# A second group of negative maxima turned inside the attention pairs, and a statistic placed ahead of a modulation sum

## The edit

Two places of the program are written in another order.

At the start of attention, the second group's transposes leave the end of the gate loop and stand one chunk each behind the values of pairs 0, 1 and 2, all in bank 7 (free until head 1); ScalarE stores the chunks behind the Exps of pairs 1, 2 and 3. The scores' banks are shifted by one pair, so that pair 0 needs neither the units' banks nor the gates'. Head 1 waits for the stores, since it writes bank 7. VectorE makes the second group's negative maxima right after its last unit. ScalarE runs an Exp of one column after the last gate, whose result is not used.

Between output product and MLP, the last modulation sum goes behind the statistic of x1 (its result in bank 7), and VectorE adds `modulation(5)` after h. Three weight splits of VectorE move ahead of its wait for the root of the y2 statistic. ScalarE's added `high.upto` line stands at the end of one turn of its loop for what stood at the start of the next.

```diff
-    ada_cols = lambda i: ps[:, (7, 6, 0, 1, 2, 3)[i], 320 + KD * i:320 + KD * (i + 1)]
+    ada_cols = lambda i: ps[:, (7, 6, 0, 1, 2, 7)[i], 320 + KD * i:320 + KD * (i + 1)]
...
-        neg_max_store(1, range(2))
+        act.activation(root[:], eps[:], ACT.Exp)
...
-            b = 2 * (g % PB)
+            b = 2 * ((g + 1) % PB)
             act.activation(p[:, g % PF], ps[:, b:b + 2, 0:T], ACT.Exp, scale=HD ** -0.5).then_inc(s_exp, 1)
-            if g == 0:
-                neg_max_store(1, range(2, 3))
+            if 1 <= g <= 3:
+                neg_max_store(1, (g - 1,))
...
             act.activation(y2_sq[:, o, :], ps[:, 4 + o % 2, 0:T], ACT.Square).then_inc(s_y2q, 1)
+            high.upto(W_O + o + AHEAD + (o < KD - 1))
...
-    NEG_BANKS = ((2, 3, 2), (6, 7, 6))
+    NEG_BANKS = ((2, 3, 2), (7, 7, 7))
...
-                if u == 2 * TILES - 1:
-                    neg_max(0)
+                if (u + 1) % (2 * TILES) == 0:
+                    neg_max(u // (2 * TILES))
             low.upto(W_G + j + AHEAD)
-        neg_max(1)
...
-        low.upto(W_UP)
+        low.upto(W_UP + AHEAD - 1)
...
-        for i in (3, 4, 5):
+        for i in (3, 4):
             modulation(i)
...
         h_low(KD - 1)
+        modulation(5)
...
-                if b == 2:
-                    pe.wait_ge(s_nmq, 3 * g + 1)
+                if g or b == 2:
+                    pe.wait_ge(s_nmq, 3 + b if g else 1)
...
-        pe.wait_ge(s_mx, UNITS)
-
-        turn_neg_max(1, range(2))
...
-            elif g == 0:
+            elif g == 2:
                 pe.wait_ge(s_gs, 2 * KD)
+            elif g == 1:
+                pe.wait_ge(s_mx, UNITS)
+            else:
                 pe.wait_ge(s_nmq, 3)
...
-                keys, bank = slice((2 * jj + t) * P, (2 * jj + t + 1) * P), ps[:, 2 * (g % PB) + t, 0:T]
+                keys, bank = slice((2 * jj + t) * P, (2 * jj + t + 1) * P), ps[:, 2 * ((g + 1) % PB) + t, 0:T]
...
             if g == 0:
+                pe.wait_ge(s_v, NPAIR)
+            elif jj == 0 and h == 1:
                 pe.wait_ge(s_nmq, 2 * 3)
-                pe.wait_ge(s_v, NPAIR)
-            elif jj == 0 and h >= 2:
+            elif jj == 0:
                 pe.wait_ge(s_rec, h - 1)
...
-        scores(0)
-        scores(1)
-        turn_neg_max(1, range(2, 3))
-        scores(2)
+        for g in range(PB):
+            scores(g)
         for g in range(PAIRS):
             if g + PB < PAIRS:
                 scores(g + PB)
             values(g)
+            if g < 3:
+                turn_neg_max(1, (g,))
...
-        for i in range(2, PARTS):
+        for i in range(2, PARTS - 1):
             ada_sums(i)
         pe.wait_ge(s_std2, 1)
         for k in range(KD):
             pe.wait_ge(s_x1q, k // 2 + 1)
             statistic(stat_bank, y2_sq, k, s_st3)
+        ada_sums(PARTS - 1)
```

## What the kernel has to compute

```python
h = rms_norm(x, mix_pre_g) * (1 + scale1) + shift1        # six modulation vectors from c @ w_ada + b_ada
z = h @ w_in                                              # q, k, v, Fourier input, two gates
q, k = rope(rms_norm(q)), rope(rms_norm(k))               # 8 query heads, 2 key heads, head dim 64
y_attn = softmax(q @ k.T * HEAD_DIM ** -0.5) @ v @ w_attn_branch
y_four = fft2(f).real @ w_fourier_branch
y = (sigmoid(g_a) * y_attn + sigmoid(g_f) * y_four) @ w_out
x = x + gate1 * rms_norm(y, mix_post_g)
h = rms_norm(x, ffn_pre_g) * (1 + scale2) + shift2
u = depthwise_conv(h @ w_up)                              # width 3, halves a and b
y = (gelu(a) * b) @ w_down
x = x + gate2 * rms_norm(y, ffn_post_g)
```

## Where the time went without the edit

| | us |
|---|---|
| runs shown | 665.46, 667.30, 716.05 |
| median | 667.3 |
| profiled execution | 670.28 |
| its slowest core (4), first to last instruction | 668.7 |
| the other cores | 656.4 to 663.7 |
| TensorE busy | 586.9 (88%) |
| VectorE busy | 421.6 (63%) |
| ScalarE busy | 330.2 (49%) |

### Profiler output for the unedited kernel

One profiled execution on the slowest core, in us unless ns is written; L12 is line 12 of the kernel. 1 busy time (PEld: TensorE's weight loads), 2 busy tenths in 40 slices (PEclk: granted clock), 3 DMA queues, 4 the chain that ended last, 5 costly groups with the idle time before them and its releaser, 6 DMA issues.

```text
span 668.7 us, 10024 instructions; the slowest of 8 cores (656.4 to 668.7 us)
## 1 busy us (share of the span) xinstructions
PE 586.9 (88%) x4066; PEld 555.0 (83%) x4066; DVE 421.6 (63%) x627; ACT 330.2 (49%) x583; POOL 62.6 (9%) x33
## 2 busy tenths in 40 slices
PE   0599479889979889979999999997899999999993
PEld 0389478776978888869999998996899999999992
DVE  1559463573897289873674577066698888874324
ACT  5654453453465652345544425433666666674420
POOL 0005420000001233211010012200000000000000
PEclk9998658777878799989999999978999999999997
DMA  8994881160650163263656234420555555555521
GB/s 257 286 301 152 266 282 42 35 218 0 198 181 32 64 217 99 98 213 132 220 179 200 64 127 158 158 63 1 189 189 181 179 178 189 186 178 172 182 72 63
DMA packets 28559, 103.63 MB, mean 155 GB/s; under 512 B 3937, under 2 KB 4706, under 8 KB 27106
## 3 DMA queue, kind: packets, MB, share of 16 engines
q1 hardware_dynamic: 28514, 103.00, 47.3%
HBM read 101.94 MB, written 1.05 MB: 154 GB/s over the span
## 4 chain that ended last, share of the span: by engine, by line
PE 68%; DVE 12%; DMA 8%; ACT 7%; issue 3%; SPq 1%; DVEq 0%; ACTq 0%
PE ps L85 16%; PE ps L86 16%; PE ps L87 16%; PE ps L1305 8%; DMA x_pair<-in_x_pairs 5%; PE ps L1100 2%; PE ps L1290 2%; PE ps L1291 2%; DMA w_st<-in_w_stream 2%; PE ps L1239 2%; DMA xt_st<-in_x_t 2%; PE ps L1110 2%; ACT w_hi L318 1%; DVE xt_lo L824 1%; DVE ada_acc L726 1%
## 5 line engine op out<-in xcount | busy, mean ns | idle before, releaser
L321 DVE TENSOR_TENSOR w_lo<-w_st,w_hi 128x1024 fp32r<-128x1024 f32 x90 | 114.2, 1279 | 64.2 <-ACT w_hi L318 64.0
L85 PE MATMUL ps<-h_hi,w_hi 128*128 128x260 f32 x480 | 138.7, 289 | 7.5 <-DVE h_lo L1031 4.8
L86 PE MATMUL ps<-h_lo,w_hi 128*128 128x260 f32 x480 | 137.6, 287 | 0.0
L87 PE MATMUL ps<-h_hi,w_lo 128*128 128x260 f32 x480 | 136.9, 285 | 0.0
L318 ACT ACTIVATE w_hi<-w_st 128x1024 fp32r<-128x1024 f32 x106 | 110.7, 1051 | 13.1 <-DMA w_st<-in_w_stream 12.8
L85 PEld LDWEIGHTS ps<-h_hi,w_hi 128*128 128x128 f32 x480 | 92.1, 192 | 10.5 <-issue 5.6
L86 PEld LDWEIGHTS ps<-h_lo,w_hi 128*128 128x128 f32 x480 | 92.0, 192 | 1.5
L87 PEld LDWEIGHTS ps<-h_hi,w_lo 128*128 128x128 f32 x480 | 92.3, 192 | 0.0
L1305 PE MATMUL ps<-p,v 128*128 128x260 f32 x256 | 66.2, 382 | 0.0
L321 POOL TENSOR_TENSOR w_lo<-w_st,w_hi 128x1024 fp32r<-128x1024 f32 x16 | 38.2, 2385 | 298.2 <-ACT w_hi L318 298.2
L1125 PE MATMUL ps<-pos,fold 128*128 128x132 f32 x256 | 41.5, 334 | 25.0 <-DVE fold L788 25.0
(11 more groups left out here) (196 smaller groups left out, 1230.1 us busy)
## 6 DMA issues: line engine op xcount, KB each, us to landing
w_st<-in_w_stream SPq DMA_DIRECT2D x106, 512.0 KB, 3.5
ada_ring<-in_w_ada SPq DMA_DIRECT2D x32, 512.0 KB, 5.0
x_pair<-in_x_pairs SPq DMA_DIRECT2D x8, 1024.0 KB, 11.7
xt_st<-in_x_t SPq DMA_DIRECT2D x16, 512.0 KB, 5.4
ada_early<-in_w_ada SPq DMA_DIRECT2D x12, 512.0 KB, 8.3
ada_st<-in_w_ada SPq DMA_DIRECT2D x4, 512.0 KB, 10.7
pos<-in_pos SPq DMA_DIRECT2D x1, 1056.0 KB
x_own<-in_x_own SPq DMA_DIRECT2D x1, 1040.0 KB, 15.3
```

The costliest lines, as they stand in the source:

```text
L85: pe.matmul(out, w_hi, x_hi, start=first, stop=False)
L86: pe.matmul(out, w_hi, x_lo, start=False, stop=False)
L87: return pe.matmul(out, w_lo, x_hi, start=False, stop=last)
L321: self.engine.tensor_tensor(w_lo[u][:], w_st[u][:], w_hi[u][:], ALU.subtract)\
```

## Forecast, written ahead of the run

TensorE was taken to bound most of the span, except a hole at attention's start and modulation sums delaying the x1 statistic before the MLP. Gains of 1.0 + 3.3 = 4.3 us took the median 667.3 to 663.0 us, range 658 to 667.

## Timing with the edit

The kernel now needs 0.9% less time.

The changed kernel takes 662.12 us (median of 13 runs, 659.91 to 666.84); the kernel before takes 668.24 us in 13 runs beside it. The ratio is 0.991, with an interval from 0.989 to 0.993: some 6 us faster, 4.6 to 7.1 by the interval, and within 2%. The forecast was 663.0 us (658 to 667), no difference of 2%.

The account below looks back on a forecast made before the run.

Parts of the forecast that it names:

- Part 1, kept clock: Start of attention: pair loop turns 3.73 us earlier, less about 1.0 for nine added transposes, leaving 2.7 us.
- Part 1, the clock lost: Start of attention: after TensorE's 2.1 us gap the clock falls, costing 1.7 us and leaving 1.0, the case chosen.
- Part 2: Between output product and MLP: the x1 statistic runs ahead of the last modulation sum, gaining 3.3 us, at most 3.6.
- at 0.206 us they free 3.3 us: Modulation sums before the MLP: sixteen of 64 records move behind the statistic, each priced at its low-clock time.
- the lower end of 1.7: Statistic of x1: if its clock stays low to the end, 1.6 us are lost and the gain is 1.7 us.
- that sign of being wrong: Before the MLP: the forecast is wrong if the statistic waits for squares; the first were expected just there.
- The cover and VectorE: Before the MLP: the 4.81 us wait for h hides the moved 3.3 us sum; VectorE is free by about 449.
- The fourth: Before the MLP: the clock also stays up, saving 1.7 us more; 659.6 us with attention's clock kept; chance 0.08.
- The fifth: Attention: a die held at a lower clock (0.81) makes the kernel slower, 20 us more, 683; chance 0.03.
- The second: Before the MLP: squares or VectorE replace the sums as the wait, little gain there, 664.6 to 666.3; chance 0.06.
- The first: Start of attention gains nothing, through two clock falls or stores stalling Exps; total near 664.0; chance 0.10.
- the third: Whole kernel: other cores or the spread of the runs cover the change, 667 us; chance 0.04.

Follow-up runs that it names:

- part 1 alone: Changed kernel with the last modulation sum, its addition and the splits put back, only the attention start changed: 679.16 us beside 680.91 for the kernel before.
- without the dummy: Changed kernel without the one-column Exp after the last gate, so the table load comes with the first real Exp: 677.58 us (3 runs).
- both with fills before the MLP: Changed kernel plus unused products, in the wait for h (670.64 us) or among the sums ahead of the statistic (675.89), beside 678.97 for the kernel before.
- part 2 alone: Kernel before with only the last modulation sum, its addition and three weight splits moved: 678.58 us (6 runs) beside 680.91.
- the changed kernel on chip C: Changed kernel unaltered, on another chip beside the kernel before: 670.46 us (9 runs), ratio 0.993.

## Review

### Why the forecast came out, step by step

**Part 1, kept clock: as forecast.** The loop was to turn 3.73 us earlier, minus 1.0 for nine transposes, 2.7 in all. On core 4, which kept the clock after, the first Exp came 6.65 us behind the last gate before and 2.84 after, 3.81 earlier, and attention fell from 93.49 to 90.67: 2.8 us. That is the 3.81 less 1.0 for the transposes, with nothing left for the stores, as forecast. One step held on core 4 but not everywhere: that the fall behind the old hole hit only time spent waiting for ScalarE. From the first Exp to the copy of head 7 the kernel before took 86.8 to 86.9 us on five cores, but 87.7, 89.1 and 87.7 on cores 2, 3 and 6, where the clock stood at 0.50 for 6.8, 10.2 and 6.8 us and so lasted into the pairs. These cores gained 3.8, 5.2 and 3.8 us in attention, more than the forecast's 2.7.

On the table load, the Trainium skill (ScalarE: Activation LUTs, What ACT_TABLE_LOAD costs) puts some 1380 ns of drain beside it. The chain after disagrees as the earlier trace rows did: the load starts at 291.57, 0.01 us behind the split's end (290.61 + 0.95), and the dummy follows 0.02 us behind the load.

**Part 1, the clock lost: right in size, wrong in how often.** The price of 1.7 us was 1.6 (92.25 against 90.67). What was left is 0.6 us on core 0, where the old wait was shorter (first Exp 5.99 us behind the last gate), and 1.3 on core 7, against 1.0 forecast. The forecast took the fall as likely by five cores of eight. It came on two. In the six programs whose gap is about 2 us (the changed kernel on two chips, part 1 alone, without the dummy, and both with fills before the MLP) it came on 13 of 48 cores and cost 1.5 to 1.6 us on twelve of them and 3.0 on one; with gaps of 1.65 us (eight cores), 1.10 (eight) and 0.61 (sixteen) on none of 32. Not each core's time decides but the slowest's, and in the profiled execution that happened to be one that fell, core 0. So the chosen 1.0 fits the profile, but its frequency was read from another place in the trace.

**Part 2: the failed step is the term "at 0.206 us they free 3.3 us".** On core 4, from whose rows it was worked out, x1 shrank from 15.59 to 13.82 us, 1.8, near the lower end of 1.7. The term took it that the time at the lower clock would shrink by the records that leave it. On this core it did not. TensorE's windows at the lower clock (us, PE busy, granted clock, DMA share, GB/s), core 4 before and after:

```profile
441.99:452.23 10.24, 10.24 (x42) 0.50 0.00 0
```
```profile
425.99:436.23 10.24, 10.24 (x39) 0.50 0.00 0
```

The clock was low for 10.24 us both times. It fell 3.6 us behind the start of the sums (438.38) before and 2.3 us behind it (423.67) after, so more of the statistic now runs low in place of the records that left. What the stage saves is what 16 records take at full clock: 0.11 us each (31 in the 3.40 us ahead of the earlier trace rows, 10.19 - 6.79), so 1.8 us. On core 0 it was otherwise, before and after:

```profile
430.05:443.70 13.65, 13.65 (x53) 0.50 0.00 0
```
```profile
436.85:447.09 10.24, 10.24 (x42) 0.50 0.00 0
```

Here the time at the lower clock also became 3.41 us shorter, and half of that, 1.7 us, comes on top: 3.5 of gain in all. Before, it lasted 10.24 us on cores 3, 4 and 7 and 13.65 us on the other five; after, 10.24 us on all eight. That is the 1.8 us on three cores and the 3.4 on five. The whole stage says the same. Windows of TensorE from root to root: core 4 before, core 0 before, core 0 after:

```profile
438.58:454.17 15.59, 15.56 (x79) 0.67 0.08 29
```
```profile
427.41:444.67 17.26, 17.22 (x79) 0.60 0.07 28
```
```profile
435.41:449.21 13.80, 13.80 (x66) 0.63 0.08 31
```

TensorE is busy throughout, so half of the time at the lower clock is lost, and the rest is work at full clock: 15.59 - 5.12 = 10.47, 17.26 - 6.83 = 10.43, 13.80 - 5.12 = 8.68 us. Two cores of before do the same work and differ by the clock alone; the change took 1.8 us of work away on both. The 3.3 us is thus near the gain of most cores, but for a reason other than the one given, and not the gain of the core that was costed. What sets how long the clock stays low, and why that became shorter on five cores, stays open.

**The squares.** The statistic was to start 0.9 us behind the first square's start (445.4 against 444.53), with the first pair just there. It starts 2.59 us behind it. ScalarE's row after:

```profile
441.36 0.64 ACT L664 ACTIVATE y_sq<-x 128x520 f32<-128x520 f32 x1 [4.53 <-DVE x L1010]
```

The first pair is there at 442.00 and the sums end at 443.95. TensorE's sums still set the start, and 1.95 us of the move remain to be had: this is the same missing 1.7 us, seen from the other side. On other chips that sign of being wrong did show on some cores: where the clock was low for only 6.83 us, the statistic waited for the squares, 0.26 us on core 1 of part 2 alone (x1 12.38 us) and 1.01 and 0.81 us on cores 1 and 2 of the changed kernel on chip C.

**The cover and VectorE: as forecast.** The moved sum lies inside the wait, which shrank from 4.81 to 3.13 us. VectorE is early; its rows on core 0 show the one split that remains and the wait for the standard deviation:

```profile
444.62 1.22 DVE L321 TENSOR_TENSOR w_lo<-w_st,w_hi 128x1024 fp32r<-128x1024 f32 x1
...
449.72 1.78 DVE L1021 RECIPROCAL t_rstd<-t_std 128x260 f32<-128x260 f32 x1 [3.89 <-ACT t_std L669]
```

**The sum.** 4.3 us were forecast, against the 667.3 us of the runs shown. Beside the same program's runs the gain was 5.9. That five cores gained 3.4 in x1 and six kept the clock in attention would fit it; the stages of the runs that were not profiled are not known. On the pair of cores that the two profiles call slowest, the two stages gave 3.1. The predicted time was near the measured one, with one term too large for the core it was worked out for and the clock's term too small for most others: that it came this near is in part luck.

**The rivals.** The fourth, a clock that stays up ahead of the MLP, did not happen: the first products ran at 0.52 as in the earlier trace rows.

```profile
453.98:457.50 3.52, 3.52 (x17) 0.52 0.02 5
```

The experiments show that it can be had, 1.5 us on eight cores, by other means. The fifth did not happen either: the spread of attention over the cores after, 90.64 to 92.25, is that of the one fall at its start. The second came half true on core 4, where part 2 gave 1.8 us, but on this chip neither squares nor VectorE took the place of the sums. The first and the third did not come.

### To carry to other kernels

Do not price a removed piece at the clock that its own rows show when the clock falls inside the stage. Split the stage into its work at full clock and its time at the lower clock: here the removed piece came off the first (1.8 us), while the second stayed at 10.24 us on some cores and lost 3.41 us on others. Read it on all cores, and give the second a range of its own. A gap of TensorE ahead of dense work can cost twice, its own length and a lower clock behind it (2.05 us and then 1.6 here, on 13 cores of 48), so a shorter gap, or other work in it, can be worth more than its length. Compare stage by stage and core by core when the two profiles name different slowest cores.

### What the hardware showed that was not expected

A gap of 2.05 us took the clock down on some cores and not on others, for the same program (0.51 on core 0, 1.00 on core 1), and a gap of 1.65 us or less in the same place on none of 32 cores. That is no safe length: earlier in the kernel before, ahead of the transposes of the queries, a gap of 1.81 us on core 5 was followed by a fall. During products of one column the granted clock fell to 0.50 although TensorE is busy throughout (6.79 of 6.79 us), and with products of 260 columns between them it fell all the same on five of eight cores.

The chip matters more than the change. The MLP took 186.9 us on all cores of the first chip and 192.5 to 195.8 on chip C, with the same program. Windows of one stretch inside it, core 0 of the changed kernel on the first chip and core 4 of it on chip C:

```profile
480.00:640.00 160.00, 160.00 (x1326) 1.00 0.58 178
```
```profile
480.00:640.00 160.00, 160.00 (x1260) 0.90 0.50 171
473.30:488.40 15.10, 15.10 (x116) 0.81 0.49 172
488.40:498.50 10.10, 10.10 (x86) 1.00 0.54 180
```

The Trainium skill (TensorE: Matmul & The Clock Gate, Seeing it yourself) tells of a limit that takes a die to 13/16 once three of its cores run dense matmuls. The 1.00 of the first chip, with all cores dense, disagrees with it. On chip C the level agrees (0.81), but it comes and goes: on this core it holds for 84 of the 160 us, and the rest is at 1.00. What decides it on a chip, no run here shows.
